# Joined changes at the seams between the stages of a hybrid decoder layer, and the exponent taken twice from PSUM

**Profile.** The page is one execution under the profiler, slowest core; times in us unless marked ns, Lnnn a source line. Parts: engine busy times, 40 slices in busy tenths (PEclk is TensorE's granted clock), DMA queues, the critical chain, the costliest instruction groups (busy, mean ns, idle before and its releaser), DMA issues. The chain is left out here.

```text
span 2775.0 us, 37513 instructions
## 1 busy us (share of the span) xinstructions
PE 2554.7 (92%) x11978; PEld 2065.2 (74%) x11978; DVE 1489.5 (54%) x1860; ACT 1052.3 (38%) x1402; POOL 984.8 (35%) x562
## 2 busy tenths in 40 slices
PE   7999998999999999969999995999799849999995
PEld 5888876888888888847777764888588737777784
DVE  6379954442000000057777775775434488888894
ACT  6234311211111111137777672000121137887884
POOL 2211121111112211127777783433233134344453
PEclk9999999999999999969999997999899869999998
DMA  6233321111222222143333317776544259897883
GB/s 190 76 108 111 110 75 59 35 57 50 71 72 72 76 71 72 57 98 97 94 89 101 100 33 225 201 213 182 155 175 151 106 211 336 292 302 251 299 278 89
DMA packets 240178, 377.29 MB, mean 136 GB/s; under 512 B 23488, under 2 KB 140224, under 8 KB 231904
## 3 DMA queue, kind: packets, MB, share of 16 engines
q1 hardware_dynamic: 223168, 331.13, 36.5%
q0 software_dynamic: 13536, 41.96, 5.9%
q10 hardware_dynamic: 3392, 3.15, 0.5%
HBM read 315.15 MB, written 112.39 MB: 154 GB/s over the span
## 5 line engine op out<-in xcount | busy, mean ns | idle before, releaser
L363 PE MATMUL p_main<-hT_hi,p_w_hi 128*128 128x512 f32 x1504 | 596.3, 396 | 0.0
L363 PE MATMUL p_main<-hT_hi,p_w_lo 128*128 128x512 f32 x1504 | 586.6, 390 | 0.0
L363 PE MATMUL p_main<-hT_lo,p_w_hi 128*128 128x512 f32 x1504 | 586.2, 390 | 0.0
L98 POOL TENSOR_TENSOR p_w_hi<-p_w_raw,ones_col 128x1024 fp32r<-128x1024 f32 x49 | 94.9, 1937 | 904.1 <-PE p_main L363 710.5
L1031 POOL TENSOR_TENSOR at_p_lo<-at_probs,at_p_hi 128x1024 fp32r<-128x1024 f32 (+1 forms) x160 | 347.9, 2187 | 130.6 <-ACT at_p_hi L1204 130.4
L363 PEld LDWEIGHTS p_main<-hT_lo,p_w_hi 128*128 128x128 f32 x1504 | 283.1, 188 | 61.1 <-issue 3.9
L363 PEld LDWEIGHTS p_main<-hT_hi,p_w_hi 128*128 128x128 f32 x1504 | 283.0, 188 | 61.2 <-issue 3.9
L363 PEld LDWEIGHTS p_main<-hT_hi,p_w_lo 128*128 128x128 f32 x1504 | 282.8, 188 | 59.6
L916 DVE COPY p_gate_bias_now<-p_gate_bias 128x1 f32 (+1 forms) x24 | 3.6, 153 | 470.4 <-ACT p_arena L686 470.4
L1242 DVE TENSOR_REDUCE at_least<-at_a 128x1 f32<-128x512 f32 (+2 forms) x320 | 181.0, 604 | 114.2 <-PE at_a L1112 94.5
L2348 DVE TENSOR_TENSOR ex_in_lo<-ex_raw_in,ex_in_hi 128x1024 fp32r<-128x1024 f32 x184 | 216.9, 1222 | 44.8 <-ACT ex_in_hi L2277 44.6
(11 more groups left out here) (293 smaller groups left out, 5000.1 us busy)
## 6 DMA issues: line engine op xcount, KB each, us to landing
ex_raw_in<-in_w_dram SPq DMA_DIRECT2D x92, 1024.0 KB
ex_raw_out<-in_w_dram SPq DMA_DIRECT2D x46, 1024.0 KB
p_w_raw<-in_w_in_dram SPq DMA_DIRECT2D x49, 512.0 KB, 4.6
branch_gates<-p_arena SPq DMA_DIRECT2D x96, 256.0 KB, 2.1
me_gate<-branch_gates SPq DMA_DIRECT2D x32, 768.0 KB, 7.3
me_w_raw<-in_w_branch_dram SPq DMA_DIRECT2D x16, 768.0 KB, 9.7
me_y_lo<-branch_out SPq DMA_DIRECT2D x12, 1024.0 KB, 10.1
p_arena<-in_x_dram SPq DMA_DIRECT2D x16, 512.0 KB, 3.9
```

Of the source, the lines that this page charges most:

```text
L98: pool.tensor_tensor(hi[:, :, :], raw[:, :, :], ones_col[:, 0:1, None].broadcast_to([P, KD, P]), ALU.mult).then_inc(weights["split_hi"], 1)
L363: m = nc.tensor.matmul(main[c][:, :], w[b][:, k, :], h[:, k, cols], start=(n == 0), stop=(n == 3 * KD - 1))
```

**Old kernel.**

| | before |
|---|---|
| time, median of 3 runs (lowest to highest) | 2771.97 us (2766.55 to 2772.44) |
| the profiled execution: its time, and its span | 2776.76 us, 2775.0 us |
| TensorE matmul busy | 2554.7 us (92%) |
| VectorE busy | 1489.5 us (54%) |
| ScalarE busy | 1052.3 us (38%) |
| GpSimd busy | 984.8 us (35%) |
| granted TensorE clock, mean | 0.963 |

**Task.**

```python
h = rms_norm(x, g_mix)
z = h @ w_in
q, k = rms_norm(heads(z[..., OFF_Q:OFF_K]), g_q), rms_norm(heads(z[..., OFF_K:OFF_V]), g_k)
log_f = log_sigmoid(z[..., OFF_F:OFF_P] + b_fgate)          # c = cumsum(log_f)
y_a = causal_softmax(q @ k.T * scale + c[q] - c[k]) @ v       # 8 heads
y_b = multiscale_pool(z[..., OFF_P:OFF_U], w_pool, s_pool)
y_c = spatial_gating(gelu(z[..., OFF_U:OFF_G]), g_sgu, w_sgu, b_sgu)
gates = sigmoid(z[..., OFF_G:] + b_gate)
merged = gates_0 * (y_a @ w_branch[0]) + gates_1 * (y_b @ w_branch[1]) + gates_2 * (y_c @ w_branch[2])
x = x + merged @ w_out
h = rms_norm(x, g_ffn)
grp = argmax(h @ w_rg + b_rg)                                 # one group of 4
top_p, top_i = top_k(softmax((h @ w_re + b_re)[grp]), 2)      # two of its 8 experts
expert = grp * 8 + top_i                                      # tokens sorted by expert, in padded blocks
out = x + sum(gate * (silu(xb @ w1[e]) * (xb @ w3[e])) @ w2[e])
```

**Patch.**

- `project`: the last pooling product is issued after the first chunk of the next pair.
- Start of `attend`: the constant rows of the first buffers are set in quarters of the width on VectorE, and the loads and sweeps wait for their quarter; those of the second buffers are set on GpSimd. Constants that are needed later are set between the first reductions.
- `attend`, each step: ScalarE takes the exponent from PSUM into the rounded high part first and then again into the unrounded tile; the copy is gone.
- End of `attend`: the first two weight tiles of `merge` and the first chunk of y of branches 1 and 2 are loaded during the last head; one weight tile and both pieces of y are split there. `merge` takes the branches in the order 1, 2, 0, with its loads reordered, and one loop of VectorE in it is unrolled.
- `project_out`: the first two tiles of the merged activations are split on ScalarE and VectorE, not on GpSimd.
- `route`: the plan of blocks is made with one block per partition and turned into rows by small TensorE products; VectorE copies the rows into the plan after four slot steps. Four one-hot operations become one.

```diff
-                if k >= 1:
+                if 1 <= k < GROUPS * NCH:
                     pool_product(k - 1)
...
+                    if s == 0 and isinstance(g, int):
+                        pool_product(GROUPS * NCH - 1)
...
         def sem(name):
             return ctx.enter_context(nc.semaphore("at_" + name))
 
-        q_a = [sb(f"q_a{b}", [P, S], F32R) for b in range(2)]
-        q_b = [sb(f"q_b{b}", [P, S], F32R) for b in range(2)]
-        k_a = [sb(f"k_a{b}", [P, S], F32R) for b in range(2)]
-        k_b = [sb(f"k_b{b}", [P, S], F32R) for b in range(2)]
+
+        early = [ahead["y_hi"][0], ahead["y_hi"][1], ahead["y_lo"][0], ahead["y_lo"][1]]
+        q_a, q_b, k_a, k_b = ([e, sb(n, [P, S], F32R)] for n, e in zip(("q_a1", "q_b1", "k_a1", "k_b1"), early))
...
+            pool.wait_ge(edges_set[0], 4 * NCH + 1)
+            pool.memset(k_a[1][HD:KA, :].bitcast(F32), 0.0).then_inc(edges_set[1], 1)
+            pool.wait_ge(edges_set[1], 1)
+            pool.memset(q_a[1][HD:KA, :].bitcast(F32), 0.0).then_inc(edges_set[1], 1)
+            pool.wait_ge(edges_set[1], 2)
+            pool.memset(q_a[1][HD:HD + 2, :].bitcast(F32), 1.0).then_inc(edges_set[1], 1)
+            pool.wait_ge(edges_set[1], 3)
+            pool.memset(k_a[1][ROW_M:KA, :].bitcast(F32), -1.0).then_inc(edges_set[1], 1)
+            pool.wait_ge(edges_set[1], 4)
+            pool.memset(v_one[1][:, :, 2 * HD:2 * HD + 1].bitcast(F32), 1.0).then_inc(edges_set[1], 1)
+            pool.wait_ge(edges_set[1], 5)
...
+                pool.wait_ge(exped, t + 1)
...
+            pool.wait_ge(ahead["w_loaded"][0], 16)
+            pool.tensor_tensor(ahead["w_hi"][0][:, :, :], ahead["raw"][0][:, :, :],
+                               ones_col[:, 0:1, None].broadcast_to([P, N_BR * BR_K, P]), ALU.mult).then_inc(ahead["w_split_hi"], 1)
+            pool.wait_ge(ahead["w_split_hi"], 1)
+            pool.tensor_tensor(ahead["w_lo"][0][:, :, :], ahead["raw"][0][:, :, :], ahead["w_hi"][0][:, :, :],
+                               ALU.subtract).then_inc(ahead["w_split"], 1)
...
-                    sp.wait_ge(edges_set[b], 4)
+                    sp.wait_ge(edges_set[b], 4 * c + 1 if h == 0 else 1)
                 sp.dma_start(k_a[b][HD:HD + 2, cols].bitcast(F32), scratch["cum"][h][:, cols]).then_inc(sweep_loaded[b][c], 16)
...
+                if t == STEPS - PER_HEAD + 2:
+                    sp.wait_ge(scored, STEPS - PER_HEAD)
+                    for j in range(2):
+                        sp.dma_start(ahead["y_lo"][j][:, :].bitcast(F32).rearrange("p (k s) -> p k s", k=BR_K),
+                                     scratch["y"][ORDER[j]].rearrange("k p s -> p k s")[:, :, 0:CH]).then_inc(ahead["y_loaded"][j], 16)
+                    w_view = w_branch.rearrange("o b (k p) n -> p (o b k) n", p=P)
+                    for b in range(2):
+                        sp.dma_start(ahead["raw"][b][:, :, :], w_view[:, :, b * P:(b + 1) * P]).then_inc(ahead["w_loaded"][b], 16)
...
+                    if h == 0:
+                        pe.wait_ge(edges_set[0], 4 * (i // TPC + 1))
...
+                if t >= 3:
+                    act.wait_ge(weighed, t - 2)
+                nc.scalar.activation(p_hi[t % 3][:, :, left:CH], st_ps[t % 2][:, :, left:CH], ACT.Exp, scale=-1.0).then_inc(high, 1)
                 if t >= 2:
                     act.wait_ge(low, t - 1)
                 nc.scalar.activation(probs[t % 2][:, :, left:CH], st_ps[t % 2][:, :, left:CH], ACT.Exp, scale=-1.0).then_inc(exped, 1)
-                act.wait_ge(exped, t + 1)
-                if t >= 3:
-                    act.wait_ge(weighed, t - 2)
-                nc.scalar.copy(p_hi[t % 3][:, :, left:CH], probs[t % 2][:, :, left:CH]).then_inc(high, 1)
...
+                if t == STEPS:
+                    for j in range(2):
+                        act.wait_ge(ahead["y_loaded"][j], 16)
+                        nc.scalar.copy(ahead["y_hi"][j][:, :], ahead["y_lo"][j][:, :].bitcast(F32)).then_inc(ahead["y_high"], 1)
...
         def _(dve):
-            for b in range(2):
-                dve.memset(q_a[b][HD:KA, :].bitcast(F32), 0.0).then_inc(edges_set[b], 1)
-                dve.memset(k_a[b][HD:KA, :].bitcast(F32), 0.0).then_inc(edges_set[b], 1)
-                if b == 0:
+            def edges(c):
+
+                cols = slice(c * CH, (c + 1) * CH)
+                dve.memset(k_a[0][HD:KA, cols].bitcast(F32), 0.0).then_inc(edges_set[0], 1)
+                dve.memset(q_a[0][HD:KA, cols].bitcast(F32), 0.0).then_inc(edges_set[0], 1)
+                dve.wait_ge(edges_set[0], 4 * c + 2)
+                dve.memset(q_a[0][HD:HD + 2, cols].bitcast(F32), 1.0).then_inc(edges_set[0], 1)
+                dve.memset(k_a[0][ROW_M:KA, cols].bitcast(F32), -1.0).then_inc(edges_set[0], 1)
+
+            edges(0)
+            dve.tensor_copy(ident_r[:, :], ident[:, :]).then_inc(frames_set, 1)
+            dve.wait_ge(consts, 4)
+            dve.tensor_copy(mask[:, :], mask_f[:, :]).then_inc(frames_set, 1)
+            edges(1)
+
+            def rest_of_frames(step):
+
+                if step == 0:
                     dve.memset(least_r[:, :, :].bitcast(F32), 0.0).then_inc(frames_set, 1)
-                dve.wait_ge(edges_set[b], 2)
-                dve.memset(q_a[b][HD:HD + 2, :].bitcast(F32), 1.0).then_inc(edges_set[b], 1)
-                dve.memset(k_a[b][ROW_M:KA, :].bitcast(F32), -1.0).then_inc(edges_set[b], 1)
-                dve.memset(v_one[b][:, :, 2 * HD:2 * HD + 1].bitcast(F32), 1.0).then_inc(edges_set[b], 1)
-                if b == 0:
-                    dve.tensor_copy(ident_r[:, :], ident[:, :]).then_inc(frames_set, 1)
-                    dve.wait_ge(consts, 4)
-                    dve.tensor_copy(mask[:, :], mask_f[:, :]).then_inc(frames_set, 1)
+                    edges(2)
+                if step == 1:
+                    edges(3)
+                if step == 2:
+                    dve.memset(v_one[0][:, :, 2 * HD:2 * HD + 1].bitcast(F32), 1.0).then_inc(edges_set[0], 1)
                     dve.tensor_copy(wide[:, :], wide_f[:, :]).then_inc(frames_set, 1)
 
...
+                    if n == CHUNKS - 1 and t == last_step(n) + 7:
+                        for j in range(2):
+                            dve.wait_ge(ahead["y_high"], j + 1)
+                            dve.tensor_tensor(ahead["y_lo"][j][:, :], ahead["y_lo"][j][:, :].bitcast(F32), ahead["y_hi"][j][:, :],
+                                              ALU.subtract).then_inc(ahead["y_low"], 1)
...
+ORDER = (1, 2, 0)
...
+        def y_tiles(kind):
+
+            tiles = [[sb(f"{kind}{s}_{b}", [P, BR_K * CH], F32R) if s or not b else ahead[kind][b - 1] for b in range(N_BR)] for s in range(3)]
+            return [[t[:, :].rearrange("p (k s) -> p k s", k=BR_K) for t in of_slot] for of_slot in tiles]
+
+        y_hi, y_lo = y_tiles("y_hi"), y_tiles("y_lo")
+        raw, w_hi, w_lo = ahead["raw"], ahead["w_hi"], ahead["w_lo"]
...
                 store_step((f + half * NF) * 2 + c, c, f, 2 * half + c)
 
-            load_w(0, 0, 0)
             load_y(0, 0)
-            load_y(0, 1)
-            load_w(0, 1, 1)
-            load_y(0, 2)
-            load_y(1, 0)
             load_step_gates(0, 0, 0, 0)
             load_y(1, 1)
+            load_step_gates(1, 1, 1, 0)
             load_y(1, 2)
-            load_step_gates(1, 1, 1, 0)
+            load_w(0, 2, 0)
+            load_y(1, 0)
             load_step_gates(2, 0, 0, 1)
-            load_y(2, 0)
+            load_w(0, 3, 1)
+            load_y(2, 1)
             load_step_gates(3, 1, 1, 1)
-            load_w(0, 2, 0)
-            load_w(0, 3, 1)
             store_step(0, 0, 0, 0)
             store_step(1, 1, 1, 0)
-            load_y(2, 1)
+            load_y(2, 2)
             store_step(2, 0, 0, 1)
             load_gates(0, 2, 0)
             store_step(3, 1, 1, 1)
             load_gates(0, 2, 1)
-            load_y(2, 2)
+            load_y(2, 0)
 
             def features(half, i, last):
...
-            split(0, 0)
             split(1, 1)
             split(0, 2, used=3 * N_BR)
             split(1, 3, used=4 * N_BR)
...
-                    for b in range(N_BR):
-                        if b == 0:
+                    for j, b in enumerate(ORDER):
+                        if j == 0:
                             pe.wait_ge(w_split, u + 1)
                         if n >= 2:
-                            pe.wait_ge(gated, (n - 2) * N_BR + b + 1)
-                        pe.wait_ge(y_low, c * N_BR + b + 1)
-                        products(c, u, u * N_BR + b, b)
+                            pe.wait_ge(gated, (n - 2) * N_BR + j + 1)
+                        pe.wait_ge(y_low, c * N_BR + j + 1)
+                        products(c, u, u * N_BR + j, b)
...
 
-            for b in range(N_BR):
-                low(0, b)
+            low(0, 2)
+            gate_and_add(0, 0)
             low(1, 0)
-            gate_and_add(0, 0)
             low(1, 1)
             low(1, 2)
...
```

(123 more changed lines are left out.)

40 lines of the change are left out of this document (19 added, 21 removed).

**Outcome.** The kernel now needs 1.4% less time.

The changed kernel takes 2734.29 us (median of 4 runs, 2728.88 to 2735.07) against 2772.2 us (median of 4 runs, 2766.55 to 2777.19): 37.9 us less, ratio 0.986 with a 95% interval of 0.9837 to 0.9882. The profiled execution took 2728.88 us (span 2727.0 us, mean granted clock 0.973).

The account below looks back on a forecast made before the run. TensorE was taken to bound the kernel, busy for 2554.7 of 2775.0 us, with gains only in its gaps between stages. Terms of minus 10, 11, 5, 6, 2 and 0 sum to minus 34 us: 2772 to 2738 us, range 2722 to 2752.

Parts of the forecast that it names:

- The exponent: Attention steps: the exponent from PSUM replaces a copy of 965 ns by an activation of 941 ns; 0 us.
- feared slower outcome: Attention: score bank released one activation (0.94 us) later stalls the next scores in 160 steps; about 2888 us; chance slower 0.03.
- The pooling product: Projection: last pooling product moves behind a chunk of matmuls, hiding most of its 6.9 us wait; minus 5 us.
- The start of attention: Projection to attention: quarter-width memsets and second set on GpSimd save about half of 21.5 us of waits; minus 10 us.
- Attention to merge: Before the merge: early loads and splits shorten a wait of up to 25.2 us, tail about 2 us longer; minus 11 us.
- Routing: Routing: small column operations replace 9.5 us of VectorE work, plan's copies enter the loop, wider one-hot operations; minus 6 us.
- The first split of the output stage: Output stage: the first merged tiles are split on ScalarE and VectorE; minus 2 us.

**Why the forecast of 2738 us came near, and which of its steps missed.**

**The main cause.** The kernel went from 2772.2 to 2734.29 us because TensorE stands for less time between stages and then runs less at half clock. By the two traces the last pooling product gives 7.9 us, the start of attention 8.2 us, the seam from attention to merge with the merge itself 15.0 us, and routing 6.3 us. Each was put back or done alone, but for the half of the 15.0 us by which the merge itself got shorter. The pooling product moved alone took the kernel before from 2774.32 to 2765.85 us (ratio 0.9972, 0.9957 to 0.9986). With the prefetch for the merge left out the changed kernel took 2743.39 us, and with the old constant rows 2745.97 us; every execution of both was longer than every one of the changed kernel. With the old routing it took 2743.09 us; there the executions overlap (2733.36 to 2744.16 against 2728.88 to 2735.07 us), and that routing takes 6.1 us more is read from the trace.

These four parts add up to 37.4 us, against 37.9 us between the medians, but that they meet so well is in part chance. The traces also differ by 7.4 us in the experts and 4.0 us in the output stage, which no run assigns to a part of the change; over eight traces the experts' stage takes 493.3 to 502.7 us. The profiled execution of before lay above its median by 4.6 us and that of after below its own by 5.4 us, so the traces lie 48.0 us apart, some 10 us more than what was timed.

**The exponent: forecast nothing, and nothing seen.** The forecast gave 0, because ScalarE was busy for 38% of the time and the low part starts when both results are there. With the old copy put back the changed kernel had a ratio of 0.9859 (0.9826 to 0.9891) to the kernel before, against 0.986. The feared slower outcome, a score bank released one activation later that stalls 160 steps, did not occur: the trace after has no wait of TensorE for a score bank, its waits for the low part are 2.1 us in all (2.3 us before), and ScalarE itself waits 156.8 us for scores. The steady part of attention took 436.2 us, against 435.4 us in the kernel before and 437.9 us with the copy put back.

**The pooling product: forecast 5 us, measured 7.7 us.** The step, that a chunk of products ahead of it hides most of its longest wait of 6.9 us, was right; the term was too small. The wait ahead of the last pooling product shrank from 6.9 to 1.5 us, which is 5.4 us; the rest, 2.3 us, is clock: some 12 products with 0.20 us more between them. In the kernel before TensorE came out of that wait at a granted clock of 0.50, its 1.2 GHz level, with products of 512 columns 0.43 us apart; in the kernel with only this move they follow at 0.23 us at a clock of 1.00, its 2.4 GHz level. The forecast counted idle time alone and never the half clock behind it. The 2.3 us are of the size by which this stage differs among the six kernels with the new code (1172.9 to 1174.9 us), so they rest on the clock and the spacing more than on the difference. The Trainium skill, "TensorE: Matmul & The Clock Gate", Part 1, describes these two levels and spacings of 426.7 and 215.7 ns; the trace agrees on the first (0.43 us) and has 0.23 us for the second, and the measured spacing is the one to count with here.

**The start of attention: forecast 10 us, measured 8.2 us.** The forecast was to win about half of two waits, 16.2 us for the cumulative rows and 5.3 us for the first reduction. The first lost 6.9 us (9.3 us are left) and the second lost nothing: two quarters of the constant rows moved between the first reductions, and TensorE stood twice for 2.7 us there. That the second wait would shrink too is the step that failed. The stretch won some 1.3 us more than these waits; its half-clock time is 34.1 us, against 44.4 us before. With the old constant rows the stretch took 49.5 us instead of 40.9 us, where the kernel before has 49.1 us.

**Attention to merge: forecast 11 us, measured 15.0 us with the merge.** The forecast was a shorter wait ahead of the merge, less about 2 us for a longer tail of attention. The wait ahead of the first merge product fell from 25.2 to 13.5 us, all of it now for attention's end; the tail of attention, from the start of the last weighing product to the issue of the last store, grew by 1.8 us (8.9 to 10.7 us). Both are near the forecast. That tail grew because the reciprocals of the last row sums queue on VectorE behind its split of y (timeline of the changed kernel):

```profile
1648.94 8.04 DVE L1330 TENSOR_TENSOR me_y_lo<-me_y_lo,me_y_hi 128x2048 fp32r<-128x2048 f32 x2 [4.71 <-ACT me_y_hi L1251]
1656.90 3.37 DVE L1309 RECIPROCAL at_sums<-at_sums 64x128 f32<-64x128 f32 x4
```

They start 4.6 us after the issue of the load of their row sums, against 2.8 us in the kernel before: the same 1.8 us. The split took 8.04 us for two pieces, against 2.29 us for one alone in the merge, and beside it GpSimd split weights in 4.80 and 5.34 us, against 2.75 and 3.51 us for the same work alone in the merge. The Trainium skill, "GPSIMD Engine Reference", Specifications, says that GpSimd's SBUF interfaces are shared with VectorE and contended when VectorE reads two SBUF inputs, as it does in this subtraction; the trace agrees. What the forecast left out is what comes behind the first product. The third group of products waits 2.8 us for attention's own branch and then runs at half clock, which gives back 3.9 us. And the merge got shorter by itself: with the prefetch left out but the new order of loads and branches and the unrolled loop kept, it took 264.3 us, against 271.5 and 269.6 us with the old code, mostly because its waits behind the first product are 1.1 us in place of 6.4 and 4.1 us. So the prefetch is worth 7.5 us in the trace and the rest of the merge's change about as much, where the forecast gave 11 us to the first and nothing to the second.

**Routing: forecast 6 us, measured 6.3 us.** The forecast was that small column operations replace most of the 9.5 us of VectorE work between the first comparison and the first one-hot block, that the plan's copies of about 2 us come inside the loop, and that the wider one-hot operations help. The 9.5 us became 1.4 us, 2.2 us came back inside the loop, and the wait ahead of the counts, where the wider operations stand, fell from 12.0 to 10.3 us. With the old routing put back into the changed kernel the stage took 60.4 us against 54.3 us.

**The first split of the output stage: forecast 2 us, measured none in the trace.** The wait of 2.1 us for the second tile went, but the weights' first split now queues behind that of both merged tiles, and the first product came 0.9 us later. With the old split put back the stage took 245.1 us against 245.2 us; the times, 2739.32 us (2728.28 to 2742.8) against 2734.29 us (2728.88 to 2735.07), do not separate the two. The step that failed is that the wait of 2.1 us would go without another one growing.

So the total came within 4 us in part by luck, because errors cancelled: too little for the pooling product (by 2.7 us) and for the merge (by 4.0 us), too much for the start of attention (by 1.8 us) and the output split (by 2 us).

**What to carry to other kernels.**

Price an idle gap of TensorE with what follows it: read the granted clock behind the gap and count the products that run at half speed. When work is brought ahead of a seam, look for the operand that cannot come early, here attention's own output; its wait took back part of the gain, as the work that stood ahead of it was too short. And work that is moved off one wait must not be put between two instructions that the same engine waits for.

**What was not expected of the hardware.**

Equal waits were followed by unequal half-clock stretches. At the start of the output stage, behind waits of 14.0 and 2.1 us, the kernel before did 11 products in 7 us at a clock of 0.50; behind 14.2 and 2.1 us the changed kernel with the old split of that stage put back did 16 at 0.77. The Trainium skill, "TensorE: Matmul & The Clock Gate", Part 1, says that the number of products run at the lower level is not fixed and differs between runs of one kernel; these two traces show such a difference, of two kernels whose code and waits agree at that place. Over the whole span, by the mean granted clock, the time at half clock went from about (1 - 0.963) / 0.5 x 2775 = 205 us to about (1 - 0.973) / 0.5 x 2727 = 147 us, where a step of 0.001 in the clock is some 5 us. Only a part of that is lost time: in these stretches TensorE was busy for 77 us before and 60 us after, and stood for the rest, so that by this estimate full speed would have given back at most half of either, 38 and 30 us.
